# PE order in a fused attention and expert kernel: late projection products moved from directly behind the V products to the end of each slot

## The edit

In PE's loop over the slots, the call of the late products moves from its place behind the V products (`experts`) to the end of the slot, behind all stages of attention, tail and routing. The other engines' programs are the same.

```diff
             for n in range(FIRST_SLOT, LAST_SLOT):
                 if n % 2 == 1 and 0 <= n - 3 < GATHERS:
                     experts(n // 2 - 1)
-                for k in range(DK):
-                    if (u := LATE_AT.get(n - k * 6 // 8)) is not None:
-                        late_project(u, k)
                 if (u := LATE_AT.get(n - 8)) is not None and u in LATE_NATURAL:
                     late_turn(u)
                 if (at := STEP_AT.get(n - 4)):
                     sums(*at)
...
                 for b in range(2):
                     if (g := GROUP_AT.get(n - 4 - 4 * b)) is not None:
                         fold_group(g, b, n)
+                for k in range(DK):
+                    if (u := LATE_AT.get(n - k * 6 // 8)) is not None:
+                        late_project(u, k)
```

## The computation

```python
q_sb, k_sb, v_sb, q_sw, k_sw, v_sw = project_heads(rms_norm(x, norm_mix), w_in)
o_sb = stick_breaking(q_sb, k_sb, v_sb, ...)            # 8 heads of 64
o_sw = sink_window_attention(q_sw, k_sw, v_sw, ...)     # window 128
h = x + concat(rms_norm(o_sb), rms_norm(o_sw)) @ w_out
# experts: for each token and head, the best 16 of 128 x 128 product keys
hid = gelu(einsum('thkd,td->thk', u[idx], rms_norm(h)))
y = h + einsum('thk,thkd->td', gate * hid, v[idx])
return rms_norm(y), k_sb, v_sb, k_sw, v_sw
```

## Baseline

| | before |
|---|---|
| time, median of 3 runs | 3330.38 us (3327.36 to 3331.89) |
| profiled execution, its own time | 3328.21 us |
| span of the profiled execution | 3326.4 us |
| PE, VectorE, ScalarE, GpSimd busy | 76%, 67%, 44%, 49% |
| DMA, mean over the span | 368 GB/s |
| chain that ended last | PE 36%, DMA 22%, VectorE 16%, issue 6%, ScalarE 5%, GpSimd 5% |

### Its profile

The page is one execution under the profiler, slowest core; times in us unless marked ns, Lnnn a source line. Parts: engine busy times, 40 slices in busy tenths (PEclk is TensorE's granted clock), DMA queues, the critical chain, the costliest instruction groups (busy, mean ns, idle before and its releaser), DMA issues.

```text
span 3326.4 us, 38385 instructions
## 1 busy us (share of the span) xinstructions
PE 2541.4 (76%) x10637; PEld 1190.0 (36%) x10637; DVE 2214.3 (67%) x5640; ACT 1452.3 (44%) x3271; POOL 1615.0 (49%) x1634
## 2 busy tenths in 40 slices
PE   7898787877877767867787768776887777786674
PEld 4465333433333323433243223432343344322221
DVE  3038856784667757676777766777767666667775
ACT  2125523552245524642466335553655377643222
POOL 1104545543544555445555554545555544546653
PEclk9899899988989888988899889988998888978888
DMA  6539999998999999999999999999999999999997
GB/s 207 169 118 346 376 417 412 380 386 332 421 407 394 379 390 388 370 364 388 384 399 369 383 409 365 383 378 415 361 390 377 403 400 398 382 362 406 414 411 299
DMA packets 242886, 1225.21 MB, mean 368 GB/s; under 512 B 30784, under 2 KB 86768, under 8 KB 106480
## 3 DMA queue, kind: packets, MB, share of 16 engines
q0 software_dynamic: 154208, 1112.07, 83.8%
q1 hardware_dynamic: 88464, 110.69, 10.1%
HBM read 1201.97 MB, written 20.79 MB: 368 GB/s over the span
## 4 chain that ended last, share of the span: by engine, by line
PE 36%; DMA 22%; DVE 16%; issue 6%; ACT 5%; POOL 5%; DVEq 4%; ACTq 2%; SPq 0%; POOLq 0%
DMA f_uv<-peer_uv,f_idx 18%; PE f_y_acc L1638 16%; DVE f_uv L1122 6%; PE f_q_ps L1575 6%; POOL f_uv L905 3%; DMA f_work<-scratch_projT 3%; PE f_z L1534 3%; PE f_z L1401 2%; ACT f_diag L1049 2%; POOL f_gate_fold L893 2%; PE f_z L1381 2%; ACT L1043 1%; ACTq L1047 1%; PE f_o_sb L1427 1%; PE f_z L1408 1%
## 5 line engine op out<-in xcount | busy, mean ns | idle before, releaser
L905 POOL DMA_INDIRECT f_uv<-peer_uv,f_idx x1056 | 1253.7, 1187 | 1551.2 <-PE f_y_acc L1638 1277.5
L1122 DVE CUSTOM_DVE_ANT_0 f_uv<-f_uv,f_x_rep 128x1024 f32<-128x1024 f32 x1056 | 1306.6, 1242 | 724.8 <-DMA f_uv<-peer_uv,f_idx 717.8
L1638 PE MATMUL f_y_acc<-f_uv,f_diag 128*64 128x512 f32 x4224 | 1237.2, 709 | 641.8 <-ACT f_diag L1049 627.3
L1638 PEld LDWEIGHTS f_y_acc<-f_uv,f_diag 128*64 128x64 f32 x4224 | 293.0, 152 | 1279.9 <-ACT f_diag L1049 822.0
L1043 ACT ACTIVATE f_act_hid<-f_hid 128x2 f32<-128x2 f32 x528 | 107.2, 203 | 1162.3 <-DVE f_hid L1122 1150.7
L893 POOL TENSOR_TENSOR f_gate_fold<-r_fold,f_gates 128x128 f32<-128x128 f32 x528 | 333.4, 632 | 9.7
L1049 ACT ACTIVATE f_diag<-f_gate_fold,f_act_hid 128x64 f32<-128x64 f32 x1056 | 309.8, 340 | 38.6 <-issue 2.4
L1575 PE MATMUL f_q_ps<-r_w_q,f_xnT 128*128 128x256 f32 x1152 | 291.4, 400 | 3.1 <-DVE f_cut L1249 2.8
L1043 ACT ACT_TABLE_LOAD x220 | 282.3, 1283 | 4.0
L918 ACT ACT_TABLE_LOAD x136 | 174.5, 1283 | 202.6 <-PE f_z L1381 135.5
L1575 PEld LDWEIGHTS f_q_ps<-r_w_q,f_xnT 128*128 128x128 f32 x1152 | 220.1, 199 | 71.7 <-issue 35.7
(11 more groups left out here) (184 smaller groups left out, 2817.7 us busy)
## 6 DMA issues: line engine op xcount, KB each, us to landing
f_uv<-peer_uv,f_idx POOLq DMA_INDIRECT x1056
f_work<-scratch_projT SPq DMA_DIRECT2D x86, 128.0 KB
w_cols<-w_blocks SPq DMA_DIRECT2D x18, 512.0 KB, 3.7
r_w_out<-w_blocks SPq DMA_DIRECT2D x36, 256.0 KB
f_work<-out_sb_v_prompt SPq DMA_DIRECT2D x72, 128.0 KB
r_w_q<-w_peer_q SPq DMA_DIRECT2D x8, 1024.0 KB, 6.7
x_in<-x_prompt SPq DMA_DIRECT2D x8, 512.0 KB, 4.5
f_q_pad<-scratch_projT SPq DMA_DIRECT2D x64, 64.0 KB
```

What stands on the lines that cost most here:

```text
L905: pool.indirect_dma_start(uv[:, n % RING, :], None, io["peer_uv"], bass.IndirectOffsetOnAxis(ap=idx[:, t % 2, head, k:k + 1], axis=0),).th ...
L1122: nc.vector.tensor_tensor_reduce(row_u, row_u, x_rep[:, g % 2, :], 1.0, 0.0, ALU.mult, ALU.add, hid[:, n // 2 % 8, n % 2:n % 2 + 1]).then_ ...
L1638: last = nc.tensor.matmul(y_acc[i * GT:(i + 1) * GT, b * 512:(b + 1) * 512], diag[:, batch % 3, i, :], uv[:, n % RING, DM + b * 512:DM + ( ...
```

## Forecast, written ahead of the run

PE was taken to bound the stretch ahead of the gathers, the DMA engines the one from the first gathers to about 920 us. Losses of +4 less 1 us gained gave +3 us: 3333 us, range 3321 to 3346.

## On the chip

Run time stayed within half a per cent, up by 0.28%.

| | before | after |
|---|---|---|
| median of 22 runs each | 3327.54 us (3313.29 to 3342.07) | 3336.93 us (3321.91 to 3348.10) |
| ratio to before, 95% interval | | 1.0028 (1.0015 to 1.0041) |
| profiled execution, its own time | 3328.21 us | 3338.51 us |
| span of the profiled execution | 3326.4 us | 3336.7 us |

The change costs 9.4 us.

What follows compares the result with a forecast made beforehand.

Steps and rivals of the forecast that it cites:

- The first gathers would start about 1 us earlier: PE-bound stretch ahead of the gathers: first routing loses two late matmuls of about 0.5 us before it; some 1 us earlier.
- A stage that waits for a transfer loses the late matmul ahead of it: Gather stretch, PE: such a stage waits 0.5 us longer in some 20 slots, 10 us at most; 3 us counted lost.
- slack hides all except 3 us: Gather stretch: V products idle 81.6 us of 620 for ScalarE's diagonals, so most of the 10 us falls into slack.
- The saturated gather queue hides the rest: Gather stretch, DMA share 1.01 at 405 GB/s: the saturated queue hides more of PE's 10 us; 3 us stay lost.
- ScalarE gets late results later, 1 us: ScalarE, which waited 36.9 us in 14 waits, gets late results later by one slot's stages; mostly off the path, 1 us.
- Sooner stages would win back a tenth of the V products' idle time: Strongest way to a faster time: stages 0.5 us sooner win back a tenth of 81.6 us, 3322 us; chance of faster 0.22.

## Afterwards

### Why the forecast had the right sign and too small a size

The main cause, outright: late matmuls that are ready at any time filled PE's waits for other engines and transfers; behind the stages they fill nothing, and the next V products wait for them as well. The full kernel lost 9.4 us (ratio 1.0028, 1.0015 to 1.0041). Cut at slot 222, where the late products end, it lost 11.3 us (936.4 to 947.7), so nothing of the loss need come from later slots. With the late matmuls last only in the 23 gather slots whose PE stage waits for a transfer (attention scores, streamed output projection) the cut kernel lost 6.0 us; ahead of the gathers the first dot product came 3.6 us later; if that late start lasts to the end, the 11.3 - 6.0 - 3.6 = 1.7 us left belong to the other slots or to scatter. The medians show which matmuls cost the time and, less sharply, in which slots; that it goes by PE's waits is read from single traces, and so it is the account that fits them best and not one that they prove.

The forecast time, 3333 us, came nearer to the measured 3336.9 than the forecast change did to the measured one, +3 against +9.4 us: it was counted from the median of three runs, 3330.4 us, and 22 runs of the kernel before gave 3327.5. That part of the near hit is luck.

- *The first gathers would start about 1 us earlier, since PE is full there and the work only rotates.* Wrong in sign: they started 3.6 us later. Where PE had been busy 49.1 of 50 us it was busy 47.5 with the new order, so waits came in even there. At the start of the fused phase PE idled 8.1 + 3.7 us around two late matmuls before the change and 14.5 us, all ahead of them, after it; smaller waits followed. PE's idle time from there to the first V products rose from 17.3 to 22.1 us. In the kernel with the late products moved only ahead of the gathers, the first dot product came 3.0 us later too.
- *A stage that waits for a transfer loses the late matmul ahead of it, 0.5 us in each of some 20 slots, 10 us at most on PE, but slack hides all except 3 us.* Right mechanism, mis-sized term: about 6.0 us (1 to 13 by the spread of the runs). The 10 us were too few: 0.5 us is the mean of one record, and each late matmul leaves two; the 23 slots hold 31 late matmuls. By the 57.7 + 64.4 us that 355 records of late products kept PE busy, that is an estimate of 21 us moved behind. The slack was an average. V products did idle 81.6 us of 620, 76.6 of it for ScalarE's diagonals, but only 8.8 us of that stood in the four stretches that hold the 23 slots (265 to 330, 425 to 482, 590 to 660 and 743 to 807 us), none in the last. At one product PE's wait for weights grew from 0.79 to 4.86 us, and the next V products began 6.4 instead of 1.9 us after that product's start.
- *The saturated gather queue hides the rest.* No run shows that it did. The DMA share was 1.01 before and 0.99 after in the same 200 us, 405 and 396 GB/s. A gather goes out only when the V products have freed its buffer (GpSimd, which issues the gathers, idled 1277.5 us of the span before the change for them), so late V products can show up as lower traffic.
- *ScalarE gets late results later, 1 us.* It was held far longer (36.9 us in 14 waits before, 84.3 us in 24 after), and it cost nothing that shows: with only each unit's last matmul at the end of the slot it was still held 44 us in the gathers, and the time was 3328.2 us against 3328.6 of the kernel before in the same series (ratio 0.9996, 0.9976 to 1.0015), in the cut kernel 936.2 against 936.4. With that last matmul in front and the other seven last, ScalarE's wait fell to 24 us and the median was 3336.4 us (ratio 1.0020, 0.9997 to 1.0043).
- *Sooner stages would win back a tenth of the V products' idle time.* No run shows such a gain in time; that idle time was the same in the traces of the full kernels (81.6 and 81.8 us), and where it fell, in the cut ones (93.0 to 83.2 us), the kernel was slower all the same.

What stays open: inside the waiting slots the runs do not part the longer wait from the late matmuls behind it, and the scores were not parted from the streamed projection. That the late start by itself costs time at the end was not shown: with the late products last only ahead of the gathers the kernel took 3331.9 us, ratio 0.9998 (0.9978 to 1.0019). Moving ScalarE's copy of late results to the end of its slot did not settle more, since PE then waited 14.3 us for it.

### What to carry to other kernels

On an engine that works in program order, put work that is ready ahead of the stages that may wait, not behind them, and do not take a stretch for full because PE is busy 49.1 of 50 us in it: its first wait and its small ones gave a delay of 3.6 us. Slack is read in the slots where the cost falls: of 76.6 us of waiting for diagonals only 8.8 us stood there. Before pricing an instruction of the program by a mean of the trace, count its records. Where runs scatter by more than the effect, end the kernel just behind the stretch in question: here 11.3 us then stood out of 936 instead of 9.4 out of 3328.

### What the runs showed of the hardware

Runs of the same kernel spread more than expected: 35 runs of the kernel before took 3308.75 to 3346.21 us. In two single executions with the same order of instructions from slot 0 on, the time from the first dot product to that of gather 224 differed by 6 us. A float32 matmul of the late products leaves two records in the trace (576 for 288). And a long wait went with a lower clock: after 4.86 us of idle PE the granted clock was 0.50 and the four matmul records of the next product took 3.78 us; after 0.79 us at the same product in the kernel before it was 1.00 and they took 1.98 us.
